# Projected channels in shared banks, a reordered start, and sixteen feed-forward chunk pairs inside the mixer's last steps

## What was changed

Three parts of the program are altered.

- Projection: in slots 0 to 6 the channel blocks (4, 0), (1, 2), (5, 6) and (7, 8) each share one PSUM bank; query blocks 1 and 2 are evicted by one ScalarE operation, and pooling blocks in twos by one VectorE operation. Blocks 4 and 0 share a bank and are still evicted one by one.
- Beginning: tiles 2 and 3, the first V rows and the first pooling channels come after the scores of item 0 instead of before; two small tables are loaded from another queue; later row loads wait for the second half of the input weights. For the norms of later tiles the squares, the normalised rows and the transposes have tables of steps of their own (`SQ1_AT`, `HB1_AT`, `TR1_AT`, and `SQ2_AT`, `HB2_AT`, `TR2_AT` for the feed-forward norm of tiles 0 to 2, whose transposes come in steps 26, 28 and 30 instead of 31, 33 and 35).
- Feed-forward: the gate and up chunks 0 to 15 of the first group run in steps 30 to 40 (`GU_AT`), in banks of the ring. Their gate is not the Silu function but z * (1 + tanh(z / 2)) / 2, one ScalarE and two VectorE operations. The last gate and up weights are loaded in step 31, the down weights in parts of 6, 8 and 8 blocks (10, 4 and 8 before) with the first in step 34, and buffers are moved so that this fits.

```diff
--- before.py
+++ after.py
...
@@ -274,12 +274,33 @@
         return a >= 2
 
 
-    N1_AT = {4 * (t // 2 - 2) + 2 + t % 2: t for t in range(4, 14)}
-    N1_AT.update({21: 14, 22: 15, 23: 16})
+
+    SQ1_AT, HB1_AT, TR1_AT = {}, {}, {}
+    for t in range(4, 14):
+        n0 = 4 * (t // 2 - 2)
+        SQ1_AT[max(n0 - 1, 0) if t % 2 == 0 else n0 + 2] = t
+        HB1_AT[n0 + 1 + 2 * (t % 2)] = t
+        TR1_AT[n0 + 2 + 2 * (t % 2)] = t
+    SQ1_AT.update({19: 14, 21: 15, 22: 16})
+    HB1_AT.update({20: 14, 22: 15, 23: 16})
+    TR1_AT.update({21: 14, 23: 15, 24: 16})
+    SQ2_AT, HB2_AT, TR2_AT = {24: 0, 26: 1, 28: 2}, {25: 0, 27: 1, 29: 2}, {26: 0, 28: 1, 30: 2}
     WO_AT = {4 * (t // 2 + 1) + 2 + 2 * (t % 2): t for t in range(16)}
     WO_AT[35 + LAG + 1] = 16
-    N2_AT = {30: 0, 32: 1, 34: 2}
     FP_BANK = {t: (0, 4)[j] if len(g) == 2 else (0, 2, 0)[j] if g[0] == 14 else (0, 2, 4)[j] for g in GROUPS for j, t in enumerate(g)}
+
+    GU_AT = {30: ((), (0,)), 31: ((1,), (2,)), 32: ((), (3,)), 33: ((4,), (5,)), 34: ((), (6,)), 35: ((7,), (8,)),
+             36: ((9,), ()), 37: ((10,), (11,)), 38: ((12,), (13,)), 39: ((14,), ()), 40: ((15,), ())}
+    EARLY = 16
+
+
+    ZG = [((4, 0), (1, 2), (3,), (5, 6), (7, 8)) if s < 7 else tuple((oc,) for oc in (4, 0, 1, 2, 3, 5, 6, 7, 8)) for s in range(8)]
+
+    def z_of(s, *ocs):
+        return [z for z in ZG[s] if z[0] in ocs]
+
+    def z_key(s, oc):
+        return ("z", s, [z for z in ZG[s] if oc in z][0])
 
     def stat(kind, n):
         base, ring_n, width = {"n1": (0, 4, 8), "mp": (32, 4, 8), "at": (64, 4, 16), "n2": (128, 4, 8), "fp": (160, 4, 8)}[kind]
...
-                    pe.wait_ge(ld_wA[0 if oc < 5 else 1], 16)
-                wc = (oc if oc < 5 else oc + 1) * 128
-                for k in range(8):
-                    m = pe.matmul(PF[bank][:, 0:n], wA[:, k, wc:wc + 128], hT[s % 2][:, k, 0:n], start=(k == 0), stop=(k == 7))
+                    pe.wait_ge(ld_wA[0 if z[0] < 5 else 1], 16)
+                for j, oc in enumerate(z):
+                    wc = (oc if oc < 5 else oc + 1) * 128
+                    for k in range(8):
+                        m = pe.matmul(PF[bank][:, j * n:(j + 1) * n], wA[:, k, wc:wc + 128], hT[s % 2][:, k, 0:n], start=(k == 0), stop=(k == 7))
                 m.then_inc(full[bank], 1)
 
             def v_rows(t):
...
                 n = GN[g]
-                gbank, ubank = (0, 1) if c % 2 == 0 else (2, 3)
+                if g == 0 and c < EARLY:
+                    gbank, ubank = next(ring), next(ring)
+                else:
+                    gbank, ubank = (0, 1) if c % 2 == 0 else (2, 3)
                 blk = min(c // 4, 4)
                 cc = (c - 4 * blk) * 128
...
-                for s, v in P.take(("g", g, c), gbank, (a_sg, act_done(g, c))):
+                for s, v in P.take(("g", g, c), gbank, (d_sg, c + 1) if g == 0 and c < EARLY else (a_sg, act_done(g, c))):
...
-            norm_transposes("n1", 3, next(ring))
-            v_rows(0)
-            v_rows(1)
-            for oc in (5, 6, 7, 8):
-                proj(0, oc)
+            for z in z_of(0, 4, 1, 3):
+                proj(0, z)
 
             pe.wait_ge(ld_j2, 16); pe.wait_ge(ld_hk, 48)
             for pi in (0, 2):
@@ -628,26 +647,37 @@
                 i, cc = n // 4, n % 4
                 if n < NITEM:
                     scores(n)
-                if n - 1 in N1_AT:
-                    norm_transposes("n1", N1_AT[n - 1], next(ring))
-                if n - 1 in N2_AT:
-                    norm_transposes("n2", N2_AT[n - 1], next(ring))
+                if n == 0:
+                    norm_transposes("n1", 2, next(ring))
+                    norm_transposes("n1", 3, next(ring))
+                    v_rows(0)
+                    v_rows(1)
+                    for z in z_of(0, 5, 7):
+                        proj(0, z)
                 if i < 7:
-                    for oc in ((), (4, 0), (3,), (5, 6))[cc]:
-                        proj(i + 1, oc)
+                    for z in z_of(i + 1, *((), (4, 0), (3,), (5, 6))[cc]):
+                        proj(i + 1, z)
+                for c in GU_AT.get(n, ((), ()))[0]:
+                    gate_up(0, c)
                 if 0 <= n - LAG < NITEM:
                     p_transposes(n - LAG)
                 if 1 <= i < 9 and cc == 0:
                     pool_map(i - 1)
+                if n in TR1_AT:
+                    norm_transposes("n1", TR1_AT[n], next(ring))
+                if n in TR2_AT:
+                    norm_transposes("n2", TR2_AT[n], next(ring))
                 if n == 5:
                     sample_caches()
                 if n in WO_AT and WO_AT[n] < 16:
                     w_out_rows(WO_AT[n])
                 if i < 7:
-                    for oc in ((), (1, 2), (), (7, 8))[cc]:
-                        proj(i + 1, oc)
+                    for z in z_of(i + 1, *((), (1, 2), (), (7, 8))[cc]):
+                        proj(i + 1, z)
                     if cc in (1, 3):
                         v_rows(2 * i + 2 + cc // 2)
+                for c in GU_AT.get(n, ((), ()))[1]:
+                    gate_up(0, c)
                 if n == 27:
                     v_rows(16)
                 if n in (28, 29):
@@ -658,7 +688,7 @@
                     w_out_rows(16)
             for g in range(6):
                 before = GROUPS[g - 1] if g > 0 else ()
-                for c in range(NFC):
+                for c in range(EARLY if g == 0 else 0, NFC):
                     gate_up(g, c)
                     if c % 5 == 1 and c // 5 < len(before):
...
+                key = ("z", s, z)
                 b = P.bank(key)
+                n = slot_len(s)
                 full_of(key)
-                if oc < 4:
-                    act.activation(out=qT[s % 2][:, :, oc, :], in_=PF[b][:, 0:256].rearrange("p (c q) -> p c q", q=64), func=AF.Copy,
-                                   scale=0.125).then_inc(a_qk, 1)
-                    if s == 7:
-                        act.activation(out=qs[:, :, oc, :], in_=PF[b][:, 256:320].rearrange("p (c q) -> p c q", q=16), func=AF.Copy,
+                if z == (1, 2):
+                    act.activation(out=qT[s % 2][:, :, 1:3, :].rearrange("p c j q -> p j c q"), in_=PF[b][:, 0:512].rearrange("p (j c q) -> p j c q", j=2, q=64),
+                                   func=AF.Copy, scale=0.125).then_inc(a_qk, 1)
+                    return
...
+            def half_tanh(c):
+
+                key = ("g", 0, c)
+                full_of(key)
+                if c > 0:
+                    act.wait_ge(d_act, c)
+                act.activation(out=sg[:, 0:GN[0]], in_=PF[P.bank(key)][:, 0:GN[0]], func=AF.Tanh, scale=0.5).then_inc(a_sg, 1)
+
             def silu(g, c):
                 key = ("g", g, c)
                 b = P.bank(key)
...
-            for oc in (4, 0, 1, 2, 3):
-                qk_copy(0, oc)
-            v_copy(0)
-            v_copy(1)
+            for z in z_of(0, 4, 1, 3):
+                qk_copy(0, z)
             for n in range(STEPS):
                 i, cc = n // 4, n % 4
                 if 0 <= n - LAG - 1 < NITEM:
                     o_copy(n - LAG - 1)
                 if i < 7:
-                    for oc in ((), (4, 0), (3,), ())[cc]:
-                        qk_copy(i + 1, oc)
+                    for z in z_of(i + 1, *((), (4, 0), (3,), ())[cc]):
+                        qk_copy(i + 1, z)
+                for c in GU_AT.get(n, ((), ()))[0]:
+                    half_tanh(c)
                 if 0 <= n - LAG < NITEM:
                     p_copy(n - LAG)
                 if 1 <= i < 9 and cc == 0:
@@ -848,29 +895,35 @@
                     act.activation(out=ksT[:, :, 0:128], in_=PSB[P.bank(("ck",))][:, 0:512].rearrange("p (b t) -> p b t", b=4), func=AF.Copy).then_inc(a_ck, 1)
                 if n < NITEM:
                     exps(n)
+                if n == 0:
+                    v_copy(0)
+                    v_copy(1)
                 if i < 7 and cc == 1:
-                    qk_copy(i + 1, 1)
-                    qk_copy(i + 1, 2)
+                    for z in z_of(i + 1, 1, 2):
+                        qk_copy(i + 1, z)
+                if n in HB1_AT:
+                    norm_rows("n1", HB1_AT[n])
+                if n in HB2_AT:
+                    norm_rows("n2", HB2_AT[n])
                 if n in WO_AT and WO_AT[n] < 16:
                     mix_squares(WO_AT[n])
                 if i < 7 and cc in (1, 3):
                     v_copy(2 * i + 2 + cc // 2)
                 if n == 27:
                     v_copy(16)
-                if n in N1_AT:
-                    norm_rows("n1", N1_AT[n])
-                if n in N2_AT:
-                    norm_rows("n2", N2_AT[n])
-                if n + 1 in N1_AT:
-                    row_squares("n1", N1_AT[n + 1])
-                if n + 1 in N2_AT:
-                    row_squares("n2", N2_AT[n + 1])
+                if n in SQ1_AT:
...
```

(132 more changed lines are left out.)

46 lines of the change are left out of this document (23 added, 23 removed).

## What the kernel has to compute

```python
def layer(x, ...):                                  # x (rows, 1024)
    h = rmsnorm(x, g_mix_pre)
    q, k, v, u = split(h @ w_in)                    # 512 + 128 + 128 + 512 columns
    a = windowed attention(q, k, v), 8 query heads of 64, 2 key heads, chunks of 64 rows,
        each against 192 keys, with a position bias and a sink per head
    m = (trailing means of u over 2, 4, 8, 16 rows, minus u) @ w_pool, scaled
    x = x + rmsnorm(concat(a, m) @ w_out, g_mix_post)
    h = rmsnorm(x, g_ffn_pre)
    f = (silu(h @ w_gate) * (h @ w_up)) @ w_down    # 2816 inner columns, 22 chunks of 128
    x = x + rmsnorm(f, g_ffn_post)
    return x + sigmoid(x @ w_ple_gate) * (p @ w_ple)
```

## Where the time went without the edit

| what | value |
| --- | --- |
| time, median of 3 | 932.4 us (930.89 to 932.85) |
| the profiled execution's own time | 932.11 us |
| its span on the slowest core | 930.4 us (cores: 920.0 to 930.4) |
| TensorE matmuls busy | 809.7 us (87%) |
| VectorE busy | 356.4 us (38%) |
| ScalarE busy | 324.8 us (35%) |
| GpSimd busy | 201.9 us (22%) |

### Its profile

How to read it: one execution, slowest core, us unless ns; L and a number is a source line. 1 busy time by engine, 2 the same in 40 slices (tenths; PEclk the granted TensorE clock), 3 DMA queues, 4 the chain that set the end, 5 groups by cost and what they waited for, 6 DMA issues and landing times.

```text
span 930.4 us, 15927 instructions; the slowest of 8 cores (920.0 to 930.4 us)
## 1 busy us (share of the span) xinstructions
PE 809.7 (87%) x5304; PEld 485.0 (52%) x5304; DVE 356.4 (38%) x575; ACT 324.8 (35%) x786; POOL 201.9 (22%) x265
## 2 busy tenths in 40 slices
PE   1778878788864699999999999999999998799984
PEld 1556555555531366545554555555555675467532
DVE  3364777767652232143233332232322331323132
ACT  2156677687562122213230333122311332122121
POOL 2235655454532111200021001200020003000000
PEclk9978999999986699999999999999999999899997
DMA  9957689932234999701120022101120121011001
GB/s 177 228 120 115 132 175 190 186 126 92 69 129 107 190 206 169 148 1 52 49 91 24 4 83 82 47 4 49 62 78 1 52 72 58 0 52 35 1 25 34
DMA packets 38438, 81.72 MB, mean 88 GB/s; under 512 B 3794, under 2 KB 20042, under 8 KB 38361
## 3 DMA queue, kind: packets, MB, share of 16 engines
q0 software_dynamic: 21136, 25.99, 20.1%
q1 hardware_dynamic: 17017, 54.57, 17.8%
q10 hardware_dynamic: 208, 0.16, 0.1%
HBM read 89.03 MB, written 17.66 MB: 115 GB/s over the span
## 4 chain that ended last, share of the span: by engine, by line
PE 72%; issue 6%; DMA 6%; ACT 6%; DVE 5%; POOL 4%; DVEq 0%; ACTq 0%; POOLq 0%; SPq 0%
PE PS L553 17%; PE PS L531 15%; PE PS L538 15%; PE PS L588 7%; PE PS L516 5%; PE PS L378 4%; DMA wA<-w_in 4%; POOL Pn L1210 2%; DMA xn<-sc_x 2%; PE PS L581 2%; ACT Sb L765 1%; PE PS L362 1%; DVE xr L951 1%; ACT hb L709 1%; POOL stats L1169 1%
## 5 line engine op out<-in xcount | busy, mean ns | idle before, releaser
L531 PE MATMUL PS<-hT,wg 128*128 128x384 bf16 (+2 forms) x1056 | 180.9, 315 | 9.6 <-DVE hT L923 5.7
L538 PE MATMUL PS<-hT,wu 128*128 128x384 bf16 (+2 forms) x1056 | 181.1, 315 | 0.5 <-DVE actT L1035 0.4
L1035 DVE TENSOR_TENSOR actT<-PS,sg 128x384 bf16<-128x384 f32 (+2 forms) x132 | 69.1, 523 | 196.7 <-PE PS L538 175.4
L531 PEld LDWEIGHTS PS<-hT,wg 128*128 128x128 bf16 x1056 | 103.1, 98 | 66.6 <-issue 10.7
L538 PEld LDWEIGHTS PS<-hT,wu 128*128 128x128 bf16 x1056 | 103.9, 99 | 56.4 <-issue 1.2
L785 ACT ACTIVATE sg<-PS 128x384 f32<-128x384 f32 (+2 forms) x132 | 61.3, 464 | 172.6 <-PE PS L531 134.1
L378 PE MATMUL PS<-hT,wA 128*128 128x256 bf16 (+1 forms) x576 | 80.2, 296 | 20.1 <-DVE xr L951 15.1
L1166 POOL TENSOR_SCALAR stats<-stats 128x1 f32<-128x1 f32 (+1 forms) x51 | 12.0, 235 | 357.3 <-ACT hb L700 177.4
L553 PE MATMUL PS<-wd_a,actT 128*128 128x512 bf16 (+1 forms) x340 | 79.2, 380 | 0.0
L378 PEld LDWEIGHTS PS<-hT,wA 128*128 128x128 bf16 x576 | 57.8, 105 | 36.3 <-issue 24.9
L1044 DVE SCALAR_TENSOR_TENSOR PS<-PS,stats,gb 128x1024 f32<-128x1024 f32 (+1 forms) x17 | 22.0, 1292 | 134.5 <-POOL stats L1169 134.5
(11 more groups left out here) (148 smaller groups left out, 1002.1 us busy)
## 6 DMA issues: line engine op xcount, KB each, us to landing
xn<-sc_x SPq DMA_DIRECT2D x27, 512.0 KB, 3.7
xn<-x_p SPq DMA_DIRECT2D x16, 512.0 KB, 7.1
xr<-x_p SPq DMA_DIRECT2D x16, 512.0 KB, 4.6
sc_x<-xr SPq DMA_DIRECT2D x16, 512.0 KB, 5.8
y_p<-xn SPq DMA_DIRECT2D x11, 512.0 KB, 2.6
wg<-w_gate POOLq DMA_DIRECT2D x4, 1024.0 KB, 14.3
wu<-w_up POOLq DMA_DIRECT2D x4, 1024.0 KB, 21.0
wA<-w_in POOLq DMA_DIRECT2D x2, 1280.0 KB, 27.9
```

Of the source, the lines that this page charges most:

```text
L531: m = pe.matmul(PF[gbank][:, 0:n], wg[blk][:, k, cc:cc + 128], hT2[:, k, 0:n], start=(k == 0), stop=(k == 7))
L538: m = pe.matmul(PF[ubank][:, 0:n], wu[blk][:, k, cc:cc + 128], hT2[:, k, 0:n], start=(k == 0), stop=(k == 7))
L1035: dve.tensor_tensor(out=actT[:, c, 0:n], in0=PF[P.bank(uk)][:, 0:n], in1=sg[:, 0:n], op=ALU.mult).then_inc(d_act, 1)
```

## Expected

The prediction took TensorE's idle time and lost clock in the mixer's last steps as room for the chunks, and TensorE as setting the pace behind them. Sum: 932.4 - 30 - 4 - 3 = 895 us, between 881 and 911.

## On the chip

About level: a run takes 0.27% more time than it did.

The changed kernel takes 935.46 us (median of 20 runs) against 932.44 us before, a ratio of 1.0027 with a 95% interval of 1.0015 to 1.0040. It is slower by a quarter of a per cent where 895 us were forecast. In some executions all cores of one die run at a lower clock and the time is longer (995.2 and 1020.7 us among these 20); medians in this document are of all runs, while ratios and the spread between cores are of the other runs only. The profiled execution has a span of 936.0 us on its slowest core, 921.8 us on its fastest.

The account below looks back on a forecast made before the run.

Parts of the forecast that it names:

- The mixer's steps: From 250 us to the first gate matmul: 30.4 us idle, about 12 us lost clock; mixer's end moves back about 12 us.
- The gain of 30 us: Sixteen chunk pairs leave the TensorE-paced stretch behind 324.75 us for the mixer's last steps; 30 us gained.
- 41.6 less 12: Chunk pairs moved into the mixer's last steps, 41.6 us, minus about 12 us by which the mixer's end moves back.
- short cover: After the mixer, the six chunks left cover the next group's tile loads poorly; one such load already cost 8.66 us.
- worst case: Chunks stretch the last eleven steps by full price, weight loads hold the first down projection; about 936 us, slower 0.03.
- The beginning: At the start, item 0 runs before the wait for the second half of the weights until 36.3 us; 4 us gained.
- Shared banks and earlier norms: Over the first 250 us, fewer evictions per slot and squares taken a step earlier give perhaps 3 us.
- A chance of 0.95 for faster: Whole kernel: probability 0.95 that the change is faster, against 0.02 for within 0.2% and 0.03 for slower.

Follow-up runs that it names:

- the two losses undone: Changed kernel with the old beginning put back and row tile 3's load issued before the mixer's last steps; 915.5 us, ratio 0.979.

## Review

### Why the prediction was wrong

The prediction was 895 us (881 to 911) from three gains: 30 us from sixteen gate and up chunk pairs moved into the mixer's last steps, 4 us from the new beginning, and 3 us from shared banks and earlier norms. The measured 935.5 us against 932.4 us is outside it and on the other side. On the median core the chunks gained 3.6 us and not 30, the new beginning cost 7 us where it was to gain 4, and what the banks and norms gave is not clear of the scatter.

**The main cause.** The chunks did leave the stretch behind the mixer, and the mixer had room for them, but the time they left behind was filled by waiting. From the last output projection to the first down projection the kernel before took 59 us (median of eight cores), with 22 chunk pairs of 2.6 us each. The changed kernel has eight pairs there (two of the sixteen stand in steps behind the last output projection), 20.8 us of work, and takes 38.7 us: 18 us are waits. They come from loads that can start only when the mixer is over, or that the program issues only then. The one that shows is the load of the next group's first row tile, in the trace of the slowest core 19.2 us from issue to landing beside the big weight loads. ScalarE runs its program in order and stood for 17.7 us before the squares of that tile, with the remaining Silus behind it, until TensorE had no free bank and stood for 13.5 us. With this one load alone issued some 55 us sooner the first down projection came 14.8 us earlier and the kernel took 926.2 us. Hidden behind it is a second, the load of the last eight blocks of the down weights, issued at the mixer's end and landing 28 us later. With the early tile load, TensorE waited 8.9 us for it in the middle of the first down projection, and with that load left out and the squares of the next row tile moved as well the kernel took 918.8 us (927.8 us with the squares moved and the load in place). In the kernel before, 57 us of gate and up matmuls covered both.

**The mixer's steps: nearly right.** The prediction read 30 us of idle time and 12 us of lost clock between 250 us and the first gate matmul, and took the mixer's end to move back by 12 us under 41.6 us of added matmuls. With the sixteen pairs taken out again and all else left, the mixer ended at 327.5 us, and with them at 341.2 us: 13.7 us, for the 36.4 us of matmuls of the fourteen pairs ahead of that point. The clock rose as read, from 0.76 to 0.97 in the window from 250 to 300 us. The Trainium skill ("TensorE: Matmul & The Clock Gate", "Part 1: The HAM clock gate") says that TensorE's default state is throttled and that activity releases the throttle; by that rule, filling the idle gaps gives clock back, and the trace agrees.

**The gain of 30 us: the step that failed.** The sum took "41.6 less 12" as gained, and treated the time behind the mixer as ruled by TensorE's matmuls alone. That was true of the stretch as it stood, busy for 57.9 of 59.1 us. It says nothing of what the next wait is once the matmuls are gone. It also counted two pairs, 5.2 us, as moved that still run behind the last output projection, so that eight were left and not six. The prediction named both loads, the tile load as a "short cover" of 8.66 us and the weight loads within its worst case, and put neither into the sum. Measured, waits took 18 us before the first down projection and 2.6 us more within it. The first-order check was in the trace of before: the last down blocks were issued at 329.1 us and landed 40.0 us later, at 369 us, 45 us behind the last output projection, while eight pairs and the first blocks' matmuls, 21 us and some, are all that stands ahead of them in the changed kernel. Measured, the first down projection came 6 us earlier than in the same kernel without the early chunks, and 3 us of it reached the end. On the slowest core even that does not show: without the early chunks the kernel took 936.0 us.

**The beginning: wrong in sign.** The prediction took the second half of the input weights, landing at 36.3 us, for what the first scores waited for, and a gain of 4 us from scoring ahead of it. What holds the first scores in the changed kernel is the position bias, which travels to device memory and back and lands at 41.3 us in the changed kernel. In the kernel before, that trip never showed as a wait, because the V rows and the pooling channels ran in front of the bias matmuls, which began without a wait at 42.4 us. Put behind the first scores, those ran from 50 to 61 us, and TensorE stood idle under the trip: 7.6 us busy in the 22 us from 20 to 42 us, against 13.8 us before. The clock came down with it, 0.53 against 0.81 in the 18 us that follow. At the first output projection the changed kernel was 9 us behind, at the end of the mixer's steady part 8 us. With the old beginning put back and everything else left the kernel took 928.2 us: the new beginning costs 7 us, where 4 us were to be gained.

**Shared banks and earlier norms: small.** From the first output projection to step 28 the median core took 161.1 us before and 159.8 us after, 1.3 us of the 3 us expected for them and for the squares. Between kernels that are alike in this stretch the same figure scatters from 159.5 to 161.6 us, so that even the 1.3 us are not shown.

**The worst case that the prediction named** was the nearer one: chunks that stretch the mixer and weight loads that hold the down projection, "about 936 us". Its first half did not happen. Its second half did in kind: the load of a row tile held the first down projection, and the weight load stood behind it as the next wait. That its 936 us are so near to the 935.5 us measured is luck: it had no loss in the beginning and gave the mixer's steps the full price of the chunks. A chance of 0.95 for faster left no room for a mechanism that the text itself had described.

**The account on the median core.** The chunks alone, against the same kernel without them. Moved ahead of the last output projection: -36.4 us. Mixer's steps longer: +13.7 us. Waits before the first down projection: 17.9 us, of which the kernel without early chunks has 1.4 us too (58.6 us for 57.2 us of matmuls), so +16.5 us. Lost between the first down projection and the gated addition: +2.6 us. That leaves a gain of 3.6 us, which is what the first transposes of the gated addition show (417.4 against 421.0 us). Against the forecast of 41.6 - 12 us, the two pairs that stayed behind took 5.2 us, the mixer's steps 1.7 us more than forecast, and the waits 19.1 us. The beginning costs 7 us, and that kernel shows it too: its first output projection is 9 us behind that of before, though its mixer's end is only 4 us behind (327.5 against 323.4 us). That 5 us come back in the last steps fits the feed-forward norms of the first tiles, which are taken sooner (in the trace of before a tile load of 4.9 us stood there on the chain), but no run took them alone. With the two losses undone the same change gives 915.5 us, 0.979 of the kernel before (0.975 to 0.983).

**The tanh form** cost ScalarE no more: 0.49 us for a chunk, as the Silu. VectorE has one operation more for each of the sixteen chunks (0.55 us); no run took the form alone. The only load of an activation table in the stretch comes with the first Silu, at 357.7 us, 1.28 us long. The Trainium skill ("ScalarE: Activation LUTs", "What ACT_TABLE_LOAD costs") gives 1283 ns for it, and the trace agrees. The same page, under "Table sets: the hidden batching unit", lists exp and tanh in one set, and the trace shows no table load between the mixer's exponentials and the early tanh.

**What stays open.** How the 7 us of the beginning divide between the order on the engines and the later row loads, and how much the two remaining waits (the last down blocks, and tile 4) could give if the loads that share the DMA engines with them, the gated addition's weights above all, were issued later; neither was tried. That the waits for loads also widen the spread of the cores is argued, not shown: it fell from 14.5 to 7.8 us when the two were undone, but no run took the spread by itself.

### What to carry to other kernels

When work is moved out of a stretch where TensorE is full, the gain is not the work moved but the distance to the next thing that ends there. List every load that lands in the stretch, with issue and landing, and every in-order engine that meets it, before the sum is made; a load that was covered for 57 us became the bound when 21 us were left. Count also which of the moved pieces really come ahead of the point from which the gain is reckoned; here two of sixteen did not. Before work is reordered around a wait, look for the trip that this work is hiding: a transfer that never shows as a wait may be the longest one, and it shows as soon as nothing stands before it. An operation whose input is a late load holds all that stands behind it on its engine, so its load belongs well ahead. Moving such an operation behind the other work is the second way; tried here for the next tile on top of the early load, it brought nothing (927.8 against 926.2 us), because the weights were the next wait.

### What the runs showed of the hardware that I had not expected

- A row tile of 512 KB took 19.2 us from issue to landing beside the weight loads at the mixer's end, where the same load takes 3.4 us in the median of the whole run. With the 2048 KB of the last down blocks not loaded, the load of the tile after it took 19.6 us.
- The 2048 KB of the last down blocks took 35.1 to 40.3 us on the eight cores of the kernel before, with 2560 KB of other weights issued 9 to 10 us ahead of them on the slowest core. They took 24.3 to 28.1 us in the changed kernel, where the weights ahead of them had landed by then on the slowest core, and 27.8 to 32.5 us without the early chunks, where 2048 KB had been issued 9 us ahead.
- Fourteen chunk pairs of 2.6 us, 36.4 us of matmuls, made a chain-bound loop only 13.7 us longer: they filled idle time, and the clock rose with them. From 300 to 325 us it was 0.63 to 0.80 on the eight cores without the chunks and 1.00 on all eight with them.
